# Front of a fused backbone step on 8 cores: scale units first in pairs, two of three column groups as blocks come, shift units and the third group last

### Which function is being tuned?

```python
mod = silu(c) @ w_mod + b_mod                   # 1024 -> 6*1024, for c_ctx (context) and c (latent)
sh1, sc1, g1, sh2, sc2, g2 = split(mod, 6)
h   = rmsnorm(x, norm1_g) * (1.0 + sc1) + sh1   # x: 128 context + 1024 latent tokens, width 1024
u, q, k, v, rg, bg = split(h @ w_in, ...)       # k: 4 heads of 256
...                                             # conv branch, retention, w_out, MLP, final norm
```

### What was edited?

Front only. The modulation units come in another order: two scale units, head 0's two key units each with a block of x behind, then three more pairs of scale units with two blocks of x behind each, and last the 8 shift units in two groups of four. Row sums are made per pair of scale units and per four shift units. While blocks come, TensorE does column groups 0 and 1 of head 0's keys (first_high, first_low). The third group, with the shift columns, is done for all 8 blocks at the end (first_last), between the norm's matmuls and the sums of the shift units. ScalarE squares a block behind its scaling and no longer ahead of it, and VectorE's low part waits for that square. TensorE's warm matmuls on constants are spread around the first sums. VectorE's operations for the decays are cut in three and come behind the first scales. The last 448 columns of the table of vectors are loaded later (ld_taps).

```diff
-PAIRS = [[("MA", M_SH1 + k), ("MA", M_SC1 + k)] for k in range(KB)]
-
-X_BEHIND = {pair[1]: [k] for k, pair in enumerate(PAIRS[:KB - 1])}
-X_BEHIND[PAIRS[KB - 2][1]] += [KB - 1]
+NSC = KB // 2
+FIRST = [[("MA", M_SC1 + 2 * p + x) for x in (0, 1)] for p in range(NSC)]
+FIRST += [[("MA", M_SH1 + 4 * p + x) for x in range(4)] for p in range(2)]
+FIRST_AT = {u: m for m, group in enumerate(FIRST) for u in group}
+FIRST_COLS = [4 * p for p in range(NSC)] + [16, 24]
+
+X_BEHIND = {group[1]: [2 * p, 2 * p + 1] for p, group in enumerate(FIRST[:NSC]) if p}
+X_BEHIND.update({("K", 0, x): [x] for x in (0, 1)})
...
-            units += [("K", 0, 0)] + PAIRS[0] + [("K", 0, 1)] + [u for pair in PAIRS[1:] for u in pair] + [("K", 1, 0)]
+            units += FIRST[0] + [("K", 0, 0), ("K", 0, 1)] + [u for group in FIRST[1:] for u in group] + [("K", 1, 0)]
...
-                sp.dma_start(vec[:, :], vecs).then_inc(ld_vec, 16)
+                sp.dma_start(vec[:, 0:V_QP], vecs[:, 0:V_QP]).then_inc(ld_vec, 16)
...
                         if old[0] == "MA":
-                            sp.wait_ge(pe_pair, old[1] % KB + 1)
+                            sp.wait_ge(pe_first, FIRST_AT[old] + 1)
...
                         sp.dma_start(rope[:, :, :], rope_t).then_inc(ld_rope, 16)
+                        sp.dma_start(vec[:, V_QP:], vecs[:, V_QP:]).then_inc(ld_taps, 16)
...
                 high(0)
-                square_x(0)
                 for k in range(KB):
-                    act.wait_ge(mod1_ok, k + 1)
+                    act.wait_ge(mod1_ok, k // 2 + 1)
+                    act.wait_ge(ld_x[k], 16)
                     for w, sl in ((0, slice(0, CTX)), (1, lat)):
                         last = act.activation(hhi[:, k, sl], xT[:, k, sl], ACT.Copy, scale=scale1[:, k, w:w + 1])
                     last.then_inc(h_hi, 1)
+                    if k == 0:
+                        high(1)
                     for w in (0, 1):
                         sl = slice(w * P, (w + 1) * P)
                         last = act.activation(hown[:, k, sl], xT[:, k, sl], ACT.Copy, scale=scale1[:, k, w:w + 1])
                     last.then_inc(h_own, 1)
-                    if k == 0:
-                        high(1)
-                    if k + 1 < KB:
-                        square_x(k + 1)
+                    square_x(k)
                 act.wait_ge(rcol_full, 1)
-                act.activation(rms[:, :], ps[:, 6, 256:256 + TT], ACT.Sqrt, bias=epsc[:, :]).then_inc(r_sqrt, 1)
-                high(2)
+                act.activation(rms[:, :], ps[:, 7, 64:64 + TT], ACT.Sqrt, bias=epsc[:, :]).then_inc(r_sqrt, 1)
                 for g in range(G3):
+                    if g == G3 - 1:
+                        high(2)
                     act.wait_ge(rrow_full, TT // G3 * (g + 1))
...
-                def pair_rows(k):
-
-                    dve.wait_ge(pe_pair, k + 1)
-                    dve.tensor_copy(flat(prow[:, :, :]), ps[:, 6, 0:2 * P]).then_inc(prow_ok, 1)
-
-                def pair_mod(k):
-
-                    if k == 0:
+                def first_rows(m):
+
+                    n = len(FIRST[m])
+                    dve.wait_ge(pe_first, m + 1)
+                    dve.tensor_copy(flat(prow[:, 0:n, :]), ps[:, 6, 0:n * P]).then_inc(prow_ok, 1)
+
+                def scale_pair(p):
+
+                    if p == 0:
                         dve.wait_ge(bias1_ok, 1)
-                    dve.wait_ge(pc_full, k + 1)
-                    shift = ps[:, 7, 4 * k:4 * k + 2]
-                    dve.tensor_scalar(mod[:, M_SH1 + k, :], shift, v(V_BM + M_SH1 + k, 1), None, ALU.add)
-                    dve.tensor_scalar(hhi[:, k, T:], shift, v(V_BM + M_SH1 + k, 1), None, ALU.add)
-                    dve.tensor_scalar(scale1[:, k, :], ps[:, 7, 4 * k + 2:4 * k + 4], bias1[:, k:k + 1], v(V_N1 + k, 1),
-                                      ALU.add, ALU.mult).then_inc(mod1_ok, 1)
+                    dve.wait_ge(pc_full, p + 1)
+                    for k in (2 * p, 2 * p + 1):
+                        last = dve.tensor_scalar(scale1[:, k, :], ps[:, 7, 2 * k:2 * k + 2], bias1[:, k:k + 1], v(V_N1 + k, 1),
+                                                 ALU.add, ALU.mult)
+                    last.then_inc(mod1_ok, 1)
+
+                def shift_four(p):
+
+                    m = NSC + p
+                    k4, four = slice(4 * p, 4 * p + 4), slice(M_SH1 + 4 * p, M_SH1 + 4 * p + 4)
+                    dve.wait_ge(pc_full, m + 1)
+                    shift = ps[:, 7, FIRST_COLS[m]:FIRST_COLS[m] + 8].rearrange("p (k w) -> p k w", w=2)
+                    bias = v(V_BM + M_SH1 + 4 * p, 4).unsqueeze(2).to_broadcast([P, 4, 2])
+                    dve.tensor_tensor(mod[:, four, :], shift, bias, ALU.add)
+                    dve.tensor_tensor(hhi[:, k4, T:], shift, bias, ALU.add).then_inc(shift_hi, 1)
+                    dve.wait_ge(shift_hi, p + 1)
+                    dve.tensor_tensor(hlo[:, k4, T:], mod[:, four, :], hhi[:, k4, T:].bitcast(F32),
+                                      ALU.subtract).then_inc(shift_ok, 1)
 
                 def low_x(k):
 
                     dve.wait_ge(h_hi, k + 1)
                     dve.wait_ge(h_own, k + 1)
+                    dve.wait_ge(sq_ok, k + 1)
                     for w, sl in ((0, slice(0, CTX)), (1, lat)):
-                        dve.scalar_tensor_tensor(hlo[:, k, sl], xT[:, k, sl], scale1[:, k, w:w + 1], hhi[:, k, sl].bitcast(F32),
-                                                 ALU.mult, ALU.subtract)
-                    dve.tensor_tensor(hlo[:, k, T:], mod[:, M_SH1 + k, :], hhi[:, k, T:].bitcast(F32),
-                                      ALU.subtract).then_inc(h_lo, 1)
+                        last = dve.scalar_tensor_tensor(hlo[:, k, sl], xT[:, k, sl], scale1[:, k, w:w + 1],
+                                                        hhi[:, k, sl].bitcast(F32), ALU.mult, ALU.subtract)
+                    last.then_inc(h_lo, 1)
...
+                first_rows(0)
+                scale_pair(0)
                 low(0)
-                pair_rows(0)
-                pair_mod(0)
+                decay_ratio()
+                decay_series((13, 11), 6)
                 low(1)
-                for k in range(KB):
-                    if k == KB - 2:
-                        add_square(KB - 1)
-                    if k + 1 < KB:
-                        pair_rows(k + 1)
-                        pair_mod(k + 1)
-                    if k + 1 < KB - 1:
-                        add_square(k + 1)
-                    low_x(k)
-                    if k == KB - 2:
-                        dve.wait_ge(r_sqrt, 1)
-                        dve.reciprocal(rcol[:, :], rms[:, :]).then_inc(rcol_ok, 1)
+                decay_series((9, 7, 5, 3), 8)
+                decay_logs()
+                for p in range(NSC):
+                    low_x(2 * p)
+                    if p:
+                        add_square(2 * p)
+                    if p + 1 < NSC:
+                        first_rows(p + 1)
+                    low_x(2 * p + 1)
+                    if p + 1 < NSC:
+                        scale_pair(p + 1)
+                    add_square(2 * p + 1)
+                dve.wait_ge(r_sqrt, 1)
+                dve.reciprocal(rcol[:, :], rms[:, :]).then_inc(rcol_ok, 1)
+                for p in (0, 1):
+                    first_rows(NSC + p)
+                    shift_four(p)
                 low(2)
...
-                def pair_sums(k):
-
-                    for u in PAIRS[k]:
+                def first_sums(m):
+
+                    for u in FIRST[m]:
                         loaded(pe, u)
-                    if k:
-                        pe.wait_ge(prow_ok, k)
-                    s = AT[PAIRS[k][0]] % RING
-                    for half in (0, 1):
-                        for j in range(CT):
-                            b = CT * half + j
-                            rows_j = slice(j * (P // CT), (j + 1) * (P // CT))
-                            mm = pe.matmul(two(ps[rows_j, 6, 0:2 * P]), condz[:, b, :], ring[:, s:s + 2, b, :],
-                                           start=(half == 0), stop=(half == 1))
-                    mm.then_inc(pe_pair, 1)
-
-                def pair_columns(k):
-
-                    pe.wait_ge(prow_ok, k + 1)
-                    for x in (0, 1):
-                        mm = pe.matmul(ps[:, 7, 4 * k + 2 * x:4 * k + 2 * x + 2], prow[:, x, :], sel4[:, :], start=True, stop=True)
+                    if m:
+                        pe.wait_ge(prow_ok, m)
+                    for x in range(0, len(FIRST[m]), 2):
+                        s = AT[FIRST[m][x]] % RING
+                        for half in (0, 1):
+                            for j in range(CT):
+                                b = CT * half + j
+                                rows_j = slice(j * (P // CT), (j + 1) * (P // CT))
```

(161 more changed lines are left out.)

### What does the profiler show before the change?

One profiled execution on the slowest core, in us unless ns is written; L12 is line 12 of the kernel. 1 busy time (PEld: TensorE's weight loads), 2 busy tenths in 40 slices (PEclk: granted clock), 3 DMA queues, 4 the chain that ended last, 5 costly groups with the idle time before them and its releaser, 6 DMA issues.

```text
span 599.2 us, 10411 instructions; the slowest of 8 cores (597.8 to 599.2 us)
## 1 busy us (share of the span) xinstructions
PE 579.9 (97%) x4386; PEld 550.2 (92%) x4386; DVE 342.9 (57%) x726; ACT 165.1 (28%) x268; POOL 61.5 (10%) x44
## 2 busy tenths in 40 slices
PE   4799999999999999999999999999999999999996
PEld 3587999999999999977789999999998999999996
DVE  4477887557365959977789743600124212276774
ACT  4565513131203430000020123810001111165651
POOL 0000221212104600000000714000000000000000
PEclk9799999999999999999999999999999999999999
DMA  8999955232139998845646899999998998899931
GB/s 233 327 327 330 306 182 188 71 107 70 41 134 292 294 337 285 235 122 206 247 147 205 254 278 311 313 273 273 257 276 254 281 289 275 265 265 341 295 136 40
DMA packets 37919, 140.21 MB, mean 234 GB/s; under 512 B 4208, under 2 KB 4336, under 8 KB 37616
## 3 DMA queue, kind: packets, MB, share of 16 engines
q1 hardware_dynamic: 37872, 139.54, 74.9%
HBM read 138.41 MB, written 1.11 MB: 233 GB/s over the span
## 4 chain that ended last, share of the span: by engine, by line
PE 95%; DMA 2%; DVE 1%; issue 0%; ACT 0%; SPq 0%; DVEq 0%
PE ps L1271 46%; PE ps L1263 13%; PE ps L1389 8%; PE ps L1503 8%; PE ps L1230 3%; PE ps L1505 3%; PE ps L1189 2%; PE ps L1352 2%; PE ps L1418 2%; PE ps L1312 2%; DMA ring<-w_shared 2%; PE ps L1168 1%; PE ps L1245 1%; PE ps L1176 1%; PE ps L1384 0%
## 5 line engine op out<-in xcount | busy, mean ns | idle before, releaser
L1271 PE MATMUL ps<-hown,ring 128*128 128x144 f32 (+1 forms) x896 | 118.1, 293 | 0.0
L1271 PEld LDWEIGHTS ps<-hown,ring 128*128 128x128 f32 x896 | 116.8, 190 | 0.4 <-ACT q L583 0.4
L971 DVE SCALAR_TENSOR_TENSOR conv<-glu,vec,conv 128x192 f32<-128x192 f32 x240 | 81.7, 416 | 0.0
L1271 PEld LDWEIGHTS ps<-h,ring 128*128 128x128 f32 x512 | 63.0, 190 | 0.7 <-issue 0.5
L1271 PE MATMUL ps<-h,ring 128*128 128x144 f32 x512 | 63.4, 286 | 0.0
L1503 PE MATMUL ps<-hidp,m2hi 128*128 128x288 f32 x256 | 62.8, 339 | 0.0
L1505 PE MATMUL ps<-hidp,m2lo 128*128 128x144 f32 x248 | 57.0, 230 | 0.0
L1503 PEld LDWEIGHTS ps<-hidp,m2hi 128*128 128x128 f32 x256 | 47.7, 189 | 0.0
L1505 PEld LDWEIGHTS ps<-hidp,m2lo 128*128 128x128 f32 x248 | 47.4, 191 | 0.0
L716 DVE TENSOR_TENSOR m2lo<-ring,m2hi 128x1024 fp32r<-128x1024 f32 x32 | 38.1, 1222 | 15.7 <-ACT m2hi L518 15.7
L518 ACT ACTIVATE m2hi<-ring 128x1024 fp32r<-128x1024 f32 x32 | 33.0, 1053 | 10.3 <-PE ps L1503 6.3
(11 more groups left out here) (216 smaller groups left out, 875.2 us busy)
## 6 DMA issues: line engine op xcount, KB each, us to landing
ring<-w_shared SPq DMA_DIRECT2D x232, 512.0 KB, 6.4
xT<-x_t SPq DMA_DIRECT2D x8, 576.0 KB, 17.6
xraw<-x_rows SPq DMA_DIRECT2D x8, 512.0 KB, 9.2
ring<-w_mine SPq DMA_DIRECT2D x6, 512.0 KB, 5.6
dist<-dist_t SPq DMA_DIRECT2D x1, 2080.0 KB, 25.8
rope<-rope_t SPq DMA_DIRECT2D x1, 1024.0 KB, 19.2
xo<-x_own SPq DMA_DIRECT2D x1, 576.0 KB, 9.4
y_t<-outb SPq DMA_DIRECT2D x2, 288.0 KB, 2.2
```

The source lines that it names most:

```text
L971: dve.scalar_tensor_tensor(grid(conv[:, k, :]), src, w, grid(conv[:, k, :]), ALU.mult, ALU.add).then_inc(cv, 1)
L1271: mm = pe.matmul(out, slot(u)[:, k, :], rhs(k), start=(first and k == 0), stop=(last and k == KB - 1))
```

### How fast was the old version?

| | |
|---|---|
| median of 3 runs | 602.58 us (601.75 to 699.51) |
| profiled execution | 601.06 us, span 599.2 us on the slowest core (597.8 to 599.2) |
| granted clock of the cores | 0.988 to 1.000 |
| TensorE busy | 579.9 us (97%); 95% of the chain that ended last |
| VectorE, ScalarE, GpSimd busy | 342.9, 165.1, 61.5 us |
| DMA | 140.21 MB, mean 234 GB/s |
| 14 to 20 us | TensorE busy 3.59 of 6.00 us, granted clock 0.50 |
| 20 to 24 us | TensorE busy 4.00 of 4.00 us, granted clock 0.56 |
| 24 to 28 us | TensorE busy 2.63 of 4.00 us, granted clock 1.00 |
| 28 to 44 us | TensorE busy 16.00 of 16.00 us, granted clock 1.00, DMA 325 to 338 GB/s |
| 44 to 56 us | TensorE busy 10.54 of 12.00 us, granted clock 1.00 |

### Faster or slower?

New time over old: 1.0199, so slower.

The changed kernel takes 614.91 us (median; 613.37 to 615.52) against 602.58 us: 12.3 us slower, ratio 1.0199 with a 95% interval of 1.0167 to 1.0231. On a second chip it took 615.20 us against 600.96 us, ratio 1.0233 (1.0214 to 1.0252). The forecast was 608.5 us, 5.9 us slower: the time lies inside the stated range, the change is twice the forecast one.

What follows compares the result with a forecast made beforehand. TensorE bound the old front; in the new, a 9.4 us ring paces each pair, the last square comes at 52 us and head 1's keys at 72, 6 us later, with nothing given back: 608.5 us, range 600.5 to 616.

Steps and rivals of the forecast that it cites:

- TensorE bound the front before: Old kernel, 28 us to end of head 0's keys: waits almost all TensorE, 4.9 us a block, 9.7 us a pair.
- A ring of waits keeps the pair of blocks at 9.4 us: Block phase: scaling, square, key matmuls, sums, copy, low part, next scales close in 9.4 us; TensorE idles some 3.7 us a round.
- The third group costs its 8.6 us behind the last block: Head 0's keys: 48 third-group matmuls at 0.18 us, 8.6 us, move behind the last block.
- The new start, and head 1's keys at 72 us: Front: first scaled block near 14.4 us instead of 17.3; head 1's keys begin at 72 us, 6 us later.
- The terms that the prediction lists behind 52 us: After the last square: norm columns 1.9, sums, rows and columns, third group 2.1 and 6.4; head 0's keys end at 71.
- the term for the clock: Front: a clock falling in TensorE's new gaps would cost up to 8 us more; named as an alternative.
- the sum: Front: scales at 24, 33.5 and 43 us, last square at 52, head 1's keys at 72, 6 us later.
- Nothing later gives it back: From head 1's keys on: the 6 us delay stays, since TensorE is over 95% of the chain.
- The route to the other side (598 us at the pace of transfers): Block phase: blocks come at transfer pace, 6.7 us a pair; head 1's keys near 61 us; no chance of its own.

### Why the prediction had the mechanism right and half of the size

The main cause of the loss: the change puts head 0's third column group and the sums of all shift units behind the last block, and the block phase does not become shorter for it. The norm's columns begin at 53 us in place of 54 us. From there to head 1's keys it takes 20.4 us on cores with the full clock, in place of 10.6 us, in which the kernel before still did key matmuls of its last blocks. On top comes half of TensorE's clock for some 10 us, which the slowest core pays.

At the full clock the parts nearly add up (before and after are from one chip, the two moves from another). Head 1's keys began at 64.4 to 65.8 us before and begin at 73.2 to 73.5 us after. With the third group alone moved behind the last block of the old kernel they begin at 69.0 to 70.4 us, about 5 us later. With the third group alone put back among the blocks of the new kernel (and 42 of the 48 2-column shift products left out) they begin at 68.5 and 69.5 us, so about 4 us of the loss remain. For these 4 us the sums and columns of the shift units behind the last block are the candidate; that is argued from their place in the trace, as no run moved them alone. Nor was any run made on the other parts of the change (squares behind the scaling, decays cut in three, the late load).

- **TensorE bound the front before: right.** Two blocks took 9.7 us, and TensorE was busy for 16.00 of 16.00 us from 28 to 44 us. It was also the pace of transfers: with the third group alone taken out of the blocks of the old kernel, blocks still came 4.92 us apart (4.94 before), with TensorE waiting and the DMA share at 1.01. So there was little to win by relieving TensorE there.
- **A ring of waits keeps the pair of blocks at 9.4 us: right.** The trace has 9.51 us, through just those steps: ScalarE's two scalings with the square between, eight key matmuls, sums, copy, low part, scales. What an open ring would give is not shown. The run that was to open it, with the next sums and scales moved ahead, closed it again through VectorE's low part: a pair took 9.4 us, and 8.8 us with the waits filled as well. The norm's columns then came 2 to 5 us earlier on most cores. With that order and the filled waits together head 1's keys began at 69.8 to 72.6 us.
- **The third group costs its 8.6 us behind the last block: right in kind, too high by itself.** The move alone in the old kernel cost 10.0 us of time, but only about 5 us at head 1's keys on cores with the full clock, since the stretch from the norm's columns to there grew by 6.6 us (17.3 in place of 10.6 us) and began 1.7 us earlier; the rest is clock. Undone in the new kernel it gave back 4.5 us of time and 6.3 us at head 1's keys on the middle core. Its 48 matmuls themselves took what was forecast: 2.14, 4.28 and, at half the clock, 3.86 us for 12, 24 and 12 of them.
- **The new start, and head 1's keys at 72 us: nearly right.** The second pair's scales were forecast for 24 us and came at 23.5 to 25.2 us; the fourth pair's for 43 us and came at 44.2 us on the slowest core. Head 1's keys begin at 73.2 to 73.5 us on the three cores whose tail ran at the full clock. The terms that the prediction lists behind 52 us add up to 18.1 us, and so to 70.1 us for the end of head 0's keys, not to its 71.
- **The step that failed is the term for the clock: nothing in the sum, 4.4 us of the 5.0 us by which the slowest core lies behind those with the full clock.** The sum held 6 us of order and no clock, and named a fall of the clock as a risk of up to 8 us beside it. It fell on every core at some point of the front. TensorE was busy for 18.97 of 26 us from 28 to 54 us on the slowest. That core had 0.50 to 0.65 in the windows from 56 to 68 us, just under the densest matmuls of the tail, and its head 1's keys began at 78.5 us. The order gives 7.6 us, from 65.8 to 73.4. The other 5.0 us are 4.4 us of clock, 24.8 in place of 20.4 us from the norm's columns on, and a start that was some 0.7 us later; 7.6 + 5.0 make the 12.6 us that the traces show. The order itself was 1.3 us above the sum. The prediction weighed one core; the metric takes the slowest of eight. In all five executions of the new kernel on the first chip the slowest core's span was 611.5 to 613.7 us and the fastest's 606.6 to 608.4 us, so that some core had the low stretch where it costs most each time.
- **That the clock is a cause of its own is shown by the run with filled waits**: with matmuls on constants in TensorE's waits, and nothing taken away, the time fell from 615.2 to 611.4 us, and its cores with full clock had head 1's keys at 72.2 and 72.3 us, the forecast's 72. Two of its cores that began the norm's columns at the same time lay 4.4 us apart at head 1's keys, one at the full clock and one at 0.55 from 54 to 64 us. What is left open is why the clock still fell there behind 54 us on six of eight cores, with no wait above 0.5 us from 28 us on.
- **Nothing later gives it back: right.** From the start of head 1's keys to the end both kernels take 533.4 us.
- **The route to the other side (598 us at the pace of transfers) did not come**: ScalarE waited 3.5 us for the scales in each pair.

The Trainium skill, "TensorE: Matmul & The Clock Gate", section "What's actually happening", says that the low clock is the resting state, and that activity releases it. The trace agrees in kind: from 28 to 54 us it shows 0.98 to 1.00 on every core with the waits filled, and 0.79 to 1.00 without. Right behind 54 us it does not: the clock fell on six of eight cores of the filled run while TensorE was busy for 4.00 of 4.00 us, and there the measurement decides.

### What carries over to other kernels?

Work taken out of a stretch pays only if that stretch then gets shorter: before moving it, ask what sets the pace once the busiest engine is relieved (here transfers in the old order, a ring through ScalarE, TensorE and VectorE in the new one, with a second ring close behind the first), and add the moved work in full where it lands. Gaps opened in TensorE's stream are not free either: price the half-clock stretch that they bring at the densest matmuls that it can reach, and on the slowest core, as a term of the sum. When eight cores share a program, compare a marker (here the start of head 1's keys) on all of them: the ones with the full clock give the price of the order, the distance of the last one from them the price of the clock. And after an edit that is to open a ring, read the chain again before its time is taken as a test.

### What was not expected of the hardware?

- Matmuls of 2 columns, each with its own 128-column weights, start 0.11 us apart at the full clock and 0.21 us apart at half; 386 columns take 0.18 us at the full clock. So 48 of them cost 5.3 us at best, an estimate. The Trainium skill, "TensorE: Matmul & The Clock Gate", section "LDWEIGHTS (loading the stationary operand)", puts a weight load at the number of its columns over 1.2 in ns, an estimate of 107 ns for 128 columns; the 0.11 us between two starts agree with it, and at the low clock the 0.21 us are twice that. Whether the weight load sets these starts no run separates.
- The clock fell to 0.50 from 72 to 76 us on a core whose TensorE was busy for all 4.00 of 4.00 us, with such matmuls to 75 us and row sums behind them, and had been busy without a gap from 60 us on. Busy time by the profile did not keep the clock.
- From 28 us on TensorE had no wait above 1.3 us between bursts of matmuls in the changed kernel, on any core, and its half-clock stretches came all the same: between blocks on three cores, mostly behind them on the others.
